# Transposing the block inverse on TensorE and ScalarE, and running merge and up projection as one stage

## What was changed

**Delta.** TI is no longer kept by a product of its own. TensorE now makes only the product for UI (`level_u`), VectorE subtracts it from UI, then TensorE transposes UI (`level_turn`, 4 transpositions) and ScalarE copies the result to TI. At the last level there was no new TI before either.

**Merge and up.** The barrier between the two stages is gone; the buffers of one are laid over those of the other. The tokens are split before the norm is known: ScalarE scales X1 by g2 and rounds it to the high part, VectorE forms the low part from X1, column by column while the last output column is still being computed (guarded by s_iu). The product with ones stands between the sixth and the seventh eighth of the first up half. The factor RN2 is applied by VectorE as it takes each half out of PSUM, in place of ScalarE's three copies. The first up chunk is split during the merge.

```diff
+ def level_turn(x, i, lev):
+     await_stage(pe, x, "dve", f"u{lev}", i)
+     for h in range(H):
+         last = pe.transpose(pm[1][:, h, :], mat["UI"][:, h, :], ident[0:n, 0:n])
...
  def level_y(x, i, lev):
-     await_stage(pe, x, "dve", f"t{lev - 1}", i)
-     await_stage(pe, x, "act", f"y{lev - 1}", i)
+     await_stage(pe, x, "act", f"turn{lev - 1}", i)
...
- def level_tu(x, i, lev):
+ def level_u(x, i, lev):
-     if lev < LEV[x]:
-         for h in range(H):
-             pe.matmul(pm[1][:, h, :], mat["UI"][:, h, :], mat["YS"][:, h, :], start=True, stop=True)
      for h in range(H):
          last = pe.matmul(pm[2][:, h, :], mat["YS"][:, h, :], mat["UI"][:, h, :], start=True, stop=True)
...
+ if lev < LEV[0]:                                   # ScalarE, behind the y copies
+     for x in range(2):
+         copy_out(x, i, f"turn{lev}", mat["TI"], pm[1])
...
- if lev < LEV[x]:                                   # VectorE
-     done(x, "dve", dve.tensor_tensor(mat["TI"], mat["TI"], pm[1], ALU.subtract))
  done(x, "dve", dve.tensor_tensor(mat["UI"], mat["UI"], pm[2], ALU.subtract))
```

```diff
- end_phase()                                        # between merge and up
...
- pe.wait_ge(s_xl, KD)                               # TensorE, before the first up chunk
+ for k in range(KD):
+     pe.wait_ge(s_xl, k + 1)
+     last = up_pass(0, 0, k)
+     if k == KD - 3:
+         pe.wait_ge(s_s2, KD)
+         pe.wait_ge(s_me[1], KD + KD // 2)
+         for t0, c0 in QUARTERS:
+             total = pe.matmul(PB[1][:, c0:c0 + TG], C("ONES"), SUM[:, t0:t0 + TG], start=True, stop=True)
+         total.then_inc(s_n2, 1)
+ last.then_inc(s_f[0], 1)
+ pe.wait_ge(s_ln2, 1)
...
+ def high_tokens(k):                                # ScalarE
+     act.wait_ge(s_iu, k + 1)                       # s_mf[1] for the last
+     act.activation(XP[0][:, k, :], X1[:, k, :], ACT.Copy, scale=V("g2", k)).then_inc(s_xh, 1)
...
+ for c in range(KD - 1):                            # VectorE
+     residual(c)
+     if c:
+         add_squares(c - 1)
+     if c == 5:
+         low_weights(0, 0)
+ add_squares(KD - 2)
+ for k in range(KD - 1):
+     low_tokens(k)                                  # XP[1] = X1 * g2 - XP[0]
+ residual(KD - 1)
+ low_tokens(KD - 1)
+ add_squares(KD - 1)
+ low_weights(1, 1)
...
+ def normed_out(i, b, m):                           # VectorE, for ScalarE's copies L2381 to L2383
+     dve.wait_ge(s_f[m], i * 2 + (b + 1))
+     dve.tensor_tensor(pad[:, 2:2 + 3 * TG], PBV[m][:, 0:3, :], RN2[:, 0:3 * TG], ALU.mult)
+     dve.tensor_tensor(pad[:, 2 + 3 * TG:2 + SEQ], PBV[m][:, 3, 0:SEQ - 3 * TG], RN2[:, 3 * TG:SEQ], ALU.mult)
+     dve.tensor_tensor(sample_of(pad)[:, :, 2:2 + DEC_T], PBV[m][:, 3, SEQ - 3 * TG:TG], RN2[:, SEQ:T], ALU.mult).then_inc(s_e[m], 1)
```

More of the change, by code:

```diff
@@ L1191, in stages @@
         def stages(lev):
[L1193 removed]
+            mid = [(f"y{k}", f"u{k}", f"turn{k}") if k < lev else (f"y{k}", f"u{k}") for k in range(1, lev + 1)]
             return {
@@ L2175, in _ @@
                         sp.dma_start(X1[:, 2 * q:2 * q + 2, :], a["X"][:, 2 * q:2 * q + 2, :]).then_inc(s_x1[q], 16)
[L2177 to L2214, removed]
@@ new lines, in _ @@
+                    for c in range(KD):
+                        pe.wait_ge(s_mwl, KD + c + 1)
+                        pe.wait_ge(s_me[c % 2], KD + c // 2)
+                        for k in range(KD):
+                            if c == 0:
+                                pe.wait_ge(s_il, KD + k + 1)
+                            last = passes(c % 2, k, KD, lambda wp: WPP[wp][c % 2][:, k, :], lambda ip: INP[ip][:, k, :])
+                            if c == KD - 1 and k < KD - 1:
+                                last.then_inc(s_iu, 1)
+                        last.then_inc(s_mf[c % 2], 1)
@@ new lines, in _ @@
+                    for w in range(1, KD + 2):
+                        high_merge(w)
+                    for m in range(2):
+                        act.wait_ge(s_mf[m], KD)
+                    for k in range(KD):
+                        act.wait_ge(s_mg, k + 1)
+                        high_input(k)
+                    for c in range(KD - 1):
+                        if c + 2 < KD:
+                            high_merge(KD + c + 2)
+                        square(c)
+                        if c == 4:
+                            high_weights(0, 0)
@@ new lines, in _, with residual, add_squares @@
+                    for k in range(KD):
+                        low_input(KD + k)
+                    own(dve.memset(SUM, 0.0))
+                    own.settle()
+                    def residual(c):
+                        dve.wait_ge(s_x1[c // 2], 16)
+                        dve.wait_ge(s_mf[c % 2], KD + c // 2 + 1)
+                        dve.tensor_tensor(quarters(X1[:, c, :]), quarters(X1[:, c, :]), PBV[c % 2], ALU.add).then_inc(s_me[c % 2], 1)
+                    def add_squares(c):
+                        dve.wait_ge(s_q2, c + 1)
+                        if c:
+                            dve.wait_ge(s_s2, c)
+                        dve.tensor_tensor(SUM, SUM, SQ2[c % 2], ALU.add).then_inc(s_s2, 1)
```

327 lines of the change are left out of this document (171 added, 156 removed).

## What the kernel has to compute

```
xn   = rms_norm(x);  parts = split(xn @ w_in)
o_a  = gated DeltaNet(q, k, v of parts)       # per 64-token block in the reference:
         a_mat = strict lower part of (k*beta) k^T * decay
         solve (I + a_mat) [w, u] = [k*beta*exp(g), v*beta]     # triangular
         v_new = u - w S;  o = q_dec S + attn v_new;  S = S*decay + k_dec^T v_new
o_b  = sparse attention over top-k keys
merged = sigmoid(gate_a) * (o_a @ w_proj_a) + sigmoid(gate_b) * (o_b @ w_proj_b)
x    = x + merged @ w_out
up   = causal_conv3(rms_norm(x, norm2_g) @ w_up)       # 2 x 2816 columns, depthwise conv
x    = x + (silu(gate + b) * (value + b)) @ w_down;   y = rms_norm(x)
```

## Baseline

| | us |
|---|---|
| median of 3 runs (2907.31 to 2910.6) | 2907.45 |
| the profiled execution, its own time | 2906.97 |
| its span in the trace | 2905.3 |
| PE busy | 2450.9 (84%) |
| DVE busy | 1738.3 (60%) |
| ACT busy | 952.6 (33%) |
| POOL busy | 610.7 (21%) |

### Its profile

How to read it: one execution, slowest core, us unless ns; L and a number is a source line. 1 busy time by engine, 2 the same in 40 slices (tenths; PEclk the granted TensorE clock), 3 DMA queues, 4 the chain that set the end, 5 groups by cost and what they waited for, 6 DMA issues and landing times. The chain is left out here.

```text
span 2905.3 us, 39495 instructions
## 1 busy us (share of the span) xinstructions
PE 2450.9 (84%) x14936; PEld 1971.9 (68%) x14936; DVE 1738.3 (60%) x2988; ACT 952.6 (33%) x1500; POOL 610.7 (21%) x618
## 2 busy tenths in 40 slices
PE   8999999996689914888663787996999999969996
PEld 5554566662356503888652466996999999969996
DVE  3337999999997875555453455444444444534444
ACT  2126444444304612222122333022222222214443
POOL 0120000000007772333233773110000000002221
PEclk9999999998899966999655798998999999989998
DMA  4330111111128884000016564310211111142111
GB/s 176 113 122 9 59 68 60 67 60 70 57 82 308 316 311 143 1 0 0 4 52 250 163 179 154 149 64 20 74 66 66 66 66 66 52 162 108 40 40 61
DMA packets 75737, 285.08 MB, mean 98 GB/s; under 512 B 11424, under 2 KB 18080, under 8 KB 69504
## 3 DMA queue, kind: packets, MB, share of 16 engines
q1 hardware_dynamic: 44608, 168.80, 15.7%
q0 software_dynamic: 30752, 113.65, 11.7%
q10 hardware_dynamic: 288, 1.44, 0.1%
HBM read 228.48 MB, written 55.44 MB: 98 GB/s over the span
## 5 line engine op out<-in xcount | busy, mean ns | idle before, releaser
L2361 PE MATMUL psum<-up_parts 128*128 128x272 f32 x4224 | 533.5, 288 | 27.9 <-DVE up_parts L2416 27.9
L2361 PEld LDWEIGHTS psum<-up_parts 128*128 128x128 f32 x4224 | 533.3, 188 | 28.7 <-issue 28.7
L478 PE MATMUL psum<-base,rest 128*128 128x364 f32 (+1 forms) x1152 | 353.8, 469 | 4.0 <-ACT rest L693 4.0
L478 PEld LDWEIGHTS psum<-base,rest 128*128 128x128 f32 x1152 | 218.4, 190 | 139.6 <-issue 6.1
L2533 PE MATMUL psum<-down_parts 128*128 128x272 f32 x2112 | 272.6, 291 | 33.7 <-DVE down_parts L2586 26.8
L2533 PEld LDWEIGHTS psum<-down_parts 128*128 128x128 f32 x2112 | 269.0, 189 | 37.4 <-DVE down_parts L2586 27.4
L623 PE MATMUL psum<-base,rest 128*128 128x364 f32 (+1 forms) x768 | 239.7, 472 | 17.9 <-ACT rest L714 13.0
L732 ACT ACTIVATE rest<-rest 128x384 bf16<-128x384 f32 (+2 forms) x192 | 184.3, 962 | 165.4 <-DVE rest L938 163.1
L623 PEld LDWEIGHTS psum<-base,rest 128*128 128x128 f32 x768 | 146.7, 191 | 111.0 <-ACT rest L714 13.4
L2188 PE MATMUL psum<-merge_parts 128*128 128x272 f32 x1536 | 197.6, 292 | 20.0 <-POOL merge_parts L2181 14.0
L2188 PEld LDWEIGHTS psum<-merge_parts 128*128 128x128 f32 x1536 | 197.2, 192 | 20.4 <-POOL merge_parts L2181 14.2
(11 more groups left out here) (411 smaller groups left out, 3755.9 us busy)
## 6 DMA issues: line engine op xcount, KB each, us to landing
rest<-in_WG SPq DMA_DIRECT2D x11, 2048.0 KB, 8.9
up<-in_WUP SPq DMA_DIRECT2D x44, 512.0 KB, 4.5
tmp_PR<-rest SPq DMA_DIRECT2D x40, 544.0 KB, 2.7
rest<-tmp_QS POOLq DMA_DIRECT2D x16, 1024.0 KB, 7.2
tmp_H<-base POOLq DMA_DIRECT2D x22, 544.0 KB, 4.9
down<-in_WDN SPq DMA_DIRECT2D x8, 1408.0 KB, 5.9
merge<-tmp_PR SPq DMA_DIRECT2D x16, 544.0 KB, 4.5
rest<-tmp_PR SPq DMA_DIRECT2D x12, 512.0 KB, 5.8
```

The source lines that it names most:

```text
L478: last = pe.matmul(PP[b][:, c0:c0 + n], weights(k), rhs(k)[:, t0:t0 + n], start=(k == 0), stop=(k == K - 1))
L2361: last = pe.matmul(PB[m][:, c0:c0 + TG], WUP[wp][b][:, k, m * P:(m + 1) * P], XP[xp][:, k, t0:t0 + TG], start=(k == 0 and n == 0), stop=(k ...
```

## Forecast, written ahead of the run

It took TensorE's issue to bound the Delta levels and a serial chain to idle TensorE 36.0 us between merge and up; -35.8 and -6.4 sum to -42.2, from 2906.97 to 2864.8, said as 2865, range 2853 to 2880.

## Measured

Run time went down by 1.5%.

| | before | after |
|---|---|---|
| median on the same chip, us | 2907.38 (2903.13 to 2910.6, 4 runs) | 2863.9 (2859.31 to 2864.49, 4 runs) |
| profiled execution, us | 2906.97 | 2864.49 |
| its span, us | 2905.3 | 2862.9 |

The ratio is 0.9848, with an interval of [0.9831, 0.9865]: 43.5 us less. The forecast was 2865.

The account below looks back on a forecast made before the run.

Parts of the forecast that it names:

- The joint, -35.8: Between merge and up: the 36.0 us with almost no TensorE work go; merge and up together -35.8 us.
- s: The end of the last merge column, from which the prediction timed each step between merge and up.
- the slow start of the up stage: First 97 up matmuls took 14.0 us at PEclk 0.86; at full pace 12.2, so -1.8 us.
- Rival B: Between merge and up: tokens, Ln or eviction late, TensorE waits 5 to 15 us; 2870 to 2880, chance 0.12.
- Delta, -6.4: Delta stage: four pairs of tiles save 7.2 us, the sample tile costs 0.8; together -6.4 us.
- The up stage: VectorE's added evictions cost nothing, 316 of 519 us busy; only behind the very last half +0.2 us.
- The turn: One tile's serial round of a Delta level, issue, waits and copies: 5.15 us, replacing an issue-bound 5.53.
- Rival A: Delta: a transposition until its copy costs what a product does, so +0 to +4 us; 2872 to 2876, chance 0.12.
- GpSimd beside VectorE: Delta: GpSimd's masks overlap VectorE's subtraction at no cost; at the slowed 1.7 it would add 16 us in all.
- Rival C: Delta: issue bounds the levels because hops overlap; up to 18 us saved there, 2853, chance 0.08.
- Rival D: Delta levels: TensorE's clock drops from resting between short groups; +65 us over 20 levels, 2936, chance 0.03.
- a shift in a stage that the change does not touch: Any untouched stage: a shift there was named as a sign that the prediction was wrong altogether; no size given.

Follow-up runs that it names:

- before_again: The kernel before, unchanged, profiled once more for the spacing of the matmuls; 2903.13 us, one execution.
- shift_before: The kernel before with 8 more unused floats (32 bytes) ahead of the up stage's split operands; 2907.62 us, ratio 0.999.
- ones_early: The changed kernel with the product with ones after the first eighth of the up stage instead of the sixth; 2873.36 us, ratio 0.9896.
- by_pairs: The changed kernel with Delta's y, product and transpositions each issued, awaited and taken out in two halves of two heads; 2851.23 us, ratio 0.9816.
- turn_on_vector: The changed kernel with the copy of the transposed blocks in the Delta levels on VectorE instead of ScalarE; 2867.21 us, ratio 0.987.

## Review

### Why the prediction was right

- **The joint, -35.8.** Measured -35.2 at equal spacing. The layout held to 0.2 us: the last residual starts at s + 1.3 (s + 1.2 said), high token 8 ends at s + 3.9 (3.7), low token 8 at s + 5.2 (5.1), the square at s + 4.9 (4.8), the sum at s + 6.5 (6.4). The product with ones cost 2010.94 - 2009.21 = 1.73, 1.84 said. The 1.8 for the slow start of the up stage held for the execution that it was read from, where 96 matmuls took 13.8 us; in `before_again` and `shift_before` they took 13.4. Ln's table came ahead of the wait, so Ln ended at 2012.55 = s + 12.4, not 13.6, and was never tight. Rival B fell with that; `ones_early` shows what B would have looked like.
- **The up stage.** VectorE busy 313 us (316 said), the eviction in three pieces 1.42 (1.45). The +0.2 behind the last half was not seen: from the last up matmul to the first down matmul 27.3 before, 27.0 after.
- **Delta, -6.4.** Measured -6.2 over ten executions, -5.5 between the two profiled ones. The turn was 5.19 against 5.15: every link came within 0.02 of its row but one, from ScalarE's copy of y (ended 1163.36) to the product (1163.45), 0.09 in place of 0.05, since the second tile's y was still being issued. Over 16 turns that is 0.6 at most. The sample tile took 1.1 more in the profiled pair, not 0.8. The term that was furthest off is the first level: the sum had 3.58 us in every pair, as if its slow start were 0.29 each time, and the four took 15.2 in place of 14.3, because the clock rose only within the level in the second and fourth pair. From first product to last y the four pairs gave 6.0 us, where the sum had 7.2; gains of 0.7 in the rest of the stage cover part of this in D. Rival A fell at its own row: a transposition's reader starts 0.70 after the first load.
- **GpSimd beside VectorE.** GpSimd's masks run from 1162.80 to 1165.30, and the subtraction at 1164.66, nearly all of it beside them, takes 0.69. The subtraction was free, as the earlier trace rows had it.
- **Rival C** did not come by itself: the ring kept TensorE from its issue bound. `by_pairs` shows that it was there to be had, and close to C's 2853.
- **Rival D.** With a rest of 0.53 us of the weight loads in each turn PEclk stays at 1.00 through the turns of the ring; behind a rest of 4.93 it is 0.53. The 1.2 GHz at the start of the second and fourth pair was not the ring's: the clock was there already in the front part before it (PEclk 0.50 from 1214.00 to 1219.34). By the Trainium skill's "TensorE: Matmul & The Clock Gate", section "A second HAM failure mode: psum-queue depth-cycling", groups that cycle through PSUM with short rests can make the clock swing; between the turns here they did not.
- **What the sum did not have.** The profiled execution of before ran its up stage and half of merge at 125.83 ns and the changed one at 125.00. By the counts of matmuls, (4224 + 768) x 0.83 ns = 4.1 us of the 42.5 were this, and it is not shown that the change brought them; between the two executions of before M itself differs by 5.4. The terms themselves came to -41.4 against -42.2; that the median landed 1.1 us from the forecast owes something to luck. The prediction had also named a shift in a stage that the change does not touch as a sign of being wrong, and there is one of +1.3 in attention and gather. It says nothing here: that stretch took 301.6 us in one execution of before and 303.8 in the other.

### What to carry to other kernels

What the Delta stage shows holds for two tiles whose steps alternate on one engine. Add up both the engine's entries for a level and one tile's full ring of issue, wait and copy: the longer one is the period, and work taken off the engine is worth nothing below the ring. This ring was shortened by letting each reader start at half the heads, until the entries alone set the pace. A serial joint between two busy stretches is covered by ordering its one dependent product late enough that its inputs are ready, and a wait there can cost more than its length: in `ones_early` 4.93 us of waiting cost 6.4, since the work behind it started at the lower clock.

### What the runs showed of the hardware

- The same matmuls (128x272, 4-byte operands) came 125.00 or 125.83 ns apart, 300 or 302 periods of 2.4 GHz. Either value holds for long stretches and can differ between two executions of one unchanged program (1122 or 1115 in 140 us). It is worth 3 to 4 us here, over half of the 0.2% by which this kernel's times can be told apart.
- A rest of 4.93 us was enough to bring the clock to 1.2 GHz for the next 3.2 us; it was back at 2.4 GHz when the product with ones was done. A rest of 0.53 us in every 5.19 us never lowered it.
- Stages that no kernel here changes moved by several us between executions: attention and gather, from the first matmul of the one stage to the first of merge, took 301.6 (before) to 307.3 us (`shift_before`, `turn_on_vector`), and the Delta stage's first matmul came at 1118.2 to 1122.6. So a term of a few us can be read only from its own stage.
